# A hybrid attention block: forget gates' logits from unrounded x tiles, and another way for the last keys

### Which function is being tuned?

```python
h = rms_norm(x, norm_mix)                       # x: (512, 2048) float32
proj = h @ w_in                                 # qa, ka, va, qb, kb, vb: 1024 columns each; f_logit: 8
qa, ka = (rms_norm(heads(p, 64), g) for p, g in ((qa, qnorm_diff), (ka, knorm_diff)))
qb, kb = (rms_norm(heads(p, 128), g) for p, g in ((qb, qnorm_fox), (kb, knorm_fox)))
oa = diff_attention(qa, ka, va)                 # softmax(q1 k1) - lam * softmax(q2 k2), 8 heads
log_f_cum = cumsum(log_sigmoid(f_logit + b_forget))
ob = softmax(qb kb / sqrt(128) + log_f_cum[t] - log_f_cum[s], s <= t) @ vb
gates = sigmoid(h @ w_gate + b_gate)
x = x + (g_diff * (oa @ w_branch_diff) + g_fox * (ob @ w_branch_fox)) @ w_out
x = x + relu(rms_norm(x, norm_mlp) @ w_mlp_up) ** 2 @ w_mlp_down
```

### What was edited?

The logits are accumulated from the x tiles as loaded (full float32, gain folded into the weights), by four matmuls behind each unit of the first key block, on four column quarters of 32; an x tile keeps its slot until then. The first tiles are no longer loaded and split in halves, and four warming matmuls stand for three. The last unit of a key block runs tile by tile, so that a bank is kept as soon as it is full. For the last keys the root runs on VectorE, and the scaling on VectorE (two tiles) and ScalarE (two). The order of LAST_KEYS and one count of own units change.

```diff
-OWN_BESIDE = ((0, 0, 0, 0, 0, 0, 0, 1), (3, 4, 4, 4, 4, 4, 4, 4), ...
+OWN_BESIDE = ((0, 0, 0, 0, 0, 0, 0, 1), (3, 3, 4, 5, 4, 4, 4, 4), ...
-LAST_KEYS = ((0, ("k_sums", 3, 0)), (2, ("k_sums", 3, 1)), (0, ("combine", 5)), (0, ("k_scale",)),
-             (5, ("k_turn", 3, 0)), (0, ("k_turn", 3, 1)), (0, ("k_turn", 3, 2)), (0, ("k_turn", 3, 3)),
-             (0, ("scores", 10)), (1, ("scores", 11)), (0, ("combine", 6)), (1, ("combine", 7)))
+LAST_KEYS = ((0, ("k_sums", 3, 0)), (0, ("k_sums", 3, 1)), (0, ("k_scale",)), (6, ("combine", 5)),
+             (1, ("k_turn", 3, 0)), (0, ("k_turn", 3, 1)), (0, ("k_turn", 3, 2)), (0, ("scores", 10)),
+             (0, ("k_turn", 3, 3)), (1, ("scores", 11)), (1, ("combine", 6)), (1, ("combine", 7)))
...
+        if b == 0:
+            steps.append(("f_part", u))
...
-WARMING = 3
+WARMING = 4
...
@@ sync: loads @@
-            first = (("x", 0), x_tiles[0], half_x_loaded), (("kv", 0, 0), stream[0], half_kv_loaded)
-            for item, source, half_loaded in first:
-                sp.dma_start(raw_of(item)[:, 0:N], source[:, 0:N]).then_inc(half_loaded, 16)
-            for item, source, _ in first:
-                sp.dma_start(raw_of(item)[:, N:W], source[:, N:W]).then_inc(loaded(item)[0], 16)
...
                     if kind == "x":
                         sp.wait_ge(x_lo, earlier[1] + 1)
+                        sp.wait_ge(f_used, earlier[1] + 1)
...
@@ scalar @@
+            def k_scale():
+                maps, width = maps_of(KV_BLOCKS - 1)
+                act.wait_ge(newton, RSQRT_STEPS * (VECTOR_ROOTS.index(LAST_SUMS) + 1))
+                for t in (2, 3):
+                    for m in range(maps):
+                        k = k_tok[:, t, width * m:width * (m + 1)]
+                        last = nc.scalar.activation(k, k, ACT.Copy, scale=k_stat[:, 5, maps * t + m:maps * t + m + 1])
+                    last.then_inc(k_scaled, 1)
...
             def kv_keep(g):
-                wait_all(act, used(("kv", g, KV_UNITS - 1)))
...
                 for t in range(TB):
+                    if t < TB - 1:
+                        act.wait_ge(tile_done, (TB - 1) * g + t + 1)
+                    else:
+                        wait_all(act, used(("kv", g, KV_UNITS - 1)))
                     nc.scalar.activation(k_tok[:, t], kv_bank[t][:, :], ACT.Copy).then_inc(kv_kept, 1)
...
@@ vector @@
-                guess_root(v)
+                if step == LAST_SUMS:
+                    rsqrt(step, v)
+                else:
+                    guess_root(v)
...
@@ tensor @@
+                if u == KV_UNITS - 1:
+                    pe.wait_ge(lo_ready, m + 1)
+                    for t in range(TB):
+                        rows = slice(P * t, P * (t + 1))
+                        for i in range(KU):
+                            k, at = KU * u + i, slice(N * i, N * (i + 1))
+                            for part, moving in ((HIGH, hi), (LOW, hi), (HIGH, lo)):
+                                done = nc.tensor.matmul(kv_bank[t][:, :], h_tile(part, k)[:, rows],
+                                                        moving[:, m % RING, at], start=False,
+                                                        stop=(k == DT - 1 and moving is lo))
+                        done.then_inc(tile_done if t < TB - 1 else unit_used, 1)
+                    return
...
-            def f_logits(step):
-                bank = open_scratch(step)
-                pe.wait_ge(wf_ready, 1)
-                for part in (HIGH, LOW):
-                    for k in range(DT):
-                        last = nc.tensor.matmul(bank[0:2 * H, :], wf_st[:, k], h_tile(part, k),
-                                                start=(part == HIGH and k == 0), stop=(part == LOW and k == DT - 1))
-                last.then_inc(filled_of(step), 1)
+            def f_part(u):
+                bank = scratch_of(("f_logits",))
+                if u == 0:
+                    pe.wait_ge(wf_ready, 1)
+                x = raw_of(("x", u))
+                for i in range(KU):
+                    for b in range(2):
+                        at = F_LOW * (2 * i + b)
+                        done = nc.tensor.matmul(bank[at:at + F_LOW, 0:2 * P], wf_st[:, KU * u + i],
+                                                x[:, S * i + 2 * P * b:S * i + 2 * P * (b + 1)], start=(u == 0),
+                                                stop=(u == KV_UNITS - 1))
+                done.then_inc(f_used, 1)
```

More of the change, by code:

```diff
@@ L75 @@
 ROWS_KEPT = 4
-OWN_BESIDE = ((0, 0, 0, 0, 0, 0, 0, 1), (3, 4, 4, 4, 4, 4, 4, 4), (4, 4, 4, 4, 3, 3, 3, 3), (4, 3, 3, 3, 3, 4, 3, 3))
-LAST_KEYS = ((0, ("k_sums", 3, 0)), (2, ("k_sums", 3, 1)), (0, ("combine", 5)), (0, ("k_scale",)),
-             (5, ("k_turn", 3, 0)), (0, ("k_turn", 3, 1)), (0, ("k_turn", 3, 2)), (0, ("k_turn", 3, 3)),
-             (0, ("scores", 10)), (1, ("scores", 11)), (0, ("combine", 6)), (1, ("combine", 7)))
+OWN_BESIDE = ((0, 0, 0, 0, 0, 0, 0, 1), (3, 3, 4, 5, 4, 4, 4, 4), (4, 4, 4, 4, 3, 3, 3, 3), (4, 3, 3, 3, 3, 4, 3, 3))
+LAST_KEYS = ((0, ("k_sums", 3, 0)), (0, ("k_sums", 3, 1)), (0, ("k_scale",)), (6, ("combine", 5)),
+             (1, ("k_turn", 3, 0)), (0, ("k_turn", 3, 1)), (0, ("k_turn", 3, 2)), (0, ("scores", 10)),
+             (0, ("k_turn", 3, 3)), (1, ("scores", 11)), (1, ("combine", 6)), (1, ("combine", 7)))
 def order_of_work():
@@ L132, in order_of_work @@
             steps.append(("stat", q - 1))
-        if q == 8:
-            steps.append(("forget_w",))
+        if q == 1:
+            steps.append(("gains",))
         if b == KV_BLOCKS - 1 and 0 < u <= ROWS_KEPT:
@@ L140, in order_of_work @@
             own_unit()
-        for name, when in (("x_stats", 9), ("lam", 9), ("f_logits", 10), ("f_turn", 12), ("f_sum", 15)):
+        for name, when in (("f_logits", 7), ("x_stats", 9), ("lam", 9), ("f_turn", 12), ("f_sum", 15)):
             if q == when:
@@ L205 @@
 LAST_TILE = ("combine", 7)
+LAST_TURN = ("k_turn", KV_BLOCKS - 1, 3)
 UNDER_RING, UNDER_H, UNDER_K = 2 * RING, 2 * KV_UNITS, 4
@@ L220, in used_up @@
 def used_up(item):
-    if item[0] in ("x", "kv"):
-        m = KV_OF[item if item[0] == "kv" else ("kv", 0, item[1])]
+    if item[0] == "x":
+        return STEP_AT["f_part", item[1]]
+    if item[0] == "kv":
+        m = KV_OF[item]
         return STEP_AT[KV_IN_ORDER[m - AHEAD]] if m >= AHEAD else 0
@@ L256 @@
 assert SCRATCH_OF["ob_turn",] % SCRATCH == 1
-POOL_ROOTS = [s for s in STEPS if s[0] in ("x_stats", "q_norm") or (s[0] == "k_sums" and s[2] == 1)]
-VECTOR_ROOTS = [s for s in STEPS if s[0] in ("oa_norm", "h2_norm")]
+LAST_SUMS = ("k_sums", KV_BLOCKS - 1, 1)
+POOL_ROOTS = [s for s in STEPS if s[0] in ("x_stats", "q_norm") or (s[0] == "k_sums" and s[2] == 1 and s != LAST_SUMS)]
+VECTOR_ROOTS = [s for s in STEPS if s == LAST_SUMS or s[0] in ("oa_norm", "h2_norm")]
 POOL_STEPS = 12
-WARMING = 3
+WARMING = 4
 QT = T // TB
@@ L322, in build @@
                 q_square = sb("q_square", [P, N], F32, early)
-                wf_raw, wf_st = sb("wf_raw", [P, DT, H], F32, early), sb("wf_st", [P, DT, 2 * H], F32R, early)
-                f_two, f_rows = sb("f_two", [P, TB, 2 * H], F32, early), sb("f_rows", [2 * H, S], F32, early)
+                wf_raw, wf_st = sb("wf_raw", [P, DT, H], F32, early), sb("wf_st", [P, DT, F_LOW], F32, early)
+                f_two, f_rows = sb("f_two", [P, 2, P], F32, early), sb("f_rows", [P, 2 * P], F32, early)
                 f_z, f_min, f_abs = (sb(name, [P, TB, H], F32, early) for name in ("f_z", "f_min", "f_abs"))
@@ L354, in build @@
         raw_loaded = [sem(f"raw_loaded{i}") for i in range(RAWS + MORE_RAWS)]
-        (cols_loaded, const_loaded, own_loaded, forget_loaded, gate_bias_loaded, rows_loaded, out_stored) = map(
-            sem, "cols_loaded const_loaded own_loaded forget_loaded gate_bias_loaded rows_loaded out_stored".split())
+        (cols_loaded, const_loaded, own_loaded, forget_loaded, bias_loaded, gate_bias_loaded, rows_loaded, out_stored) = map(
+            sem, "cols_loaded const_loaded own_loaded forget_loaded bias_loaded gate_bias_loaded rows_loaded out_stored".split())
         hi_ready, lo_ready, unit_used = map(sem, "hi_ready lo_ready unit_used".split())
         x_hi, x_lo, rows_hi, rows_lo, squared = map(sem, "x_hi x_lo rows_hi rows_lo squared".split())
-        half_x_loaded, half_kv_loaded, half_hi, half_lo = map(
-            sem, "half_x_loaded half_kv_loaded half_hi half_lo".split())
         own_ready, own_squared, q_zeroed = map(sem, "own_ready own_squared q_zeroed".split())
@@ L365, in build @@
         root_guessed, pool_newton, q_squared, tri_ready = map(sem, "root_guessed pool_newton q_squared tri_ready".split())
+        tile_done = sem("tile_done")
         kv_kept, k_squared, k_summed, k_scaled = map(sem, "kv_kept k_squared k_summed k_scaled".split())
         block_kept, q_scaled, gate_ready = map(sem, "block_kept q_scaled gate_ready".split())
```

(106 more changed lines are left out.)

### What did one profiled run look like?

How to read it: one execution, slowest core, us unless ns; L and a number is a source line. 1 busy time by engine, 2 the same in 40 slices (tenths; PEclk the granted TensorE clock), 3 DMA queues, 4 the chain that set the end, 5 groups by cost and what they waited for, 6 DMA issues and landing times.

```text
span 869.7 us, 8300 instructions; the slowest of 8 cores (860.9 to 869.7 us)
## 1 busy us (share of the span) xinstructions
PE 710.1 (82%) x3500; PEld 352.4 (41%) x3500; DVE 143.9 (17%) x276; ACT 149.9 (17%) x253; POOL 58.8 (7%) x123
## 2 busy tenths in 40 slices
PE   7999999999999979999999756666666666656665
PEld 4875565556656538888333111111111111111111
DVE  3433023433453231100211000000000000000000
ACT  4542024223244224322100000000000000000000
POOL 0003211240130220000000000000000000000000
PEclk8999999999999999999999999999999999999999
DMA  8999588765689998698999999999999999999996
GB/s 254 325 324 327 208 268 275 292 242 211 239 280 308 341 341 270 235 321 297 324 338 343 340 316 344 341 343 321 344 342 344 327 344 345 346 326 340 346 343 234
DMA packets 48758, 268.44 MB, mean 309 GB/s; under 512 B 5712, under 2 KB 5840, under 8 KB 25808
## 3 DMA queue, kind: packets, MB, share of 16 engines
q1 hardware_dynamic: 48720, 267.90, 91.1%
HBM read 267.35 MB, written 0.52 MB: 308 GB/s over the span
## 4 chain that ended last, share of the span: by engine, by line
DMA 49%; PE 41%; issue 6%; POOL 2%; DVE 1%; ACT 1%; SPq 0%; POOLq 0%; ACTq 0%
DMA raw_more<-in_pairs 31%; DMA raw<-in_pairs 15%; PE own_bank L1198 10%; PE kv_bank L1222 7%; PE kv_bank L1163 5%; PE kv_bank L1164 5%; PE kv_bank L1169 5%; PE scratch L1235 3%; DMA raw<-in_stream 3%; PE kv_bank L1198 2%; PE scratch L1250 1%; PE scratch L1274 1%; POOL k_tok L550 1%; PE scratch L1314 0%; POOL k_sq L540 0%
## 5 line engine op out<-in xcount | busy, mean ns | idle before, releaser
L1198 PE MATMUL own_bank<-raw,own_st 128*64 128x512 f32 x432 | 101.8, 601 | 9.2 <-DMA raw<-in_pairs 7.5
L1163 PE MATMUL kv_bank<-hi,h 128*128 128x512 f32 x256 | 104.0, 406 | 4.3 <-ACT hi L760 4.3
L1164 PE MATMUL kv_bank<-hi,h 128*128 128x512 f32 x256 | 101.6, 397 | 0.0
L1198 PE MATMUL own_bank<-raw_more,own_st 128*64 128x512 f32 x208 | 50.0, 603 | 21.1 <-DMA raw_more<-in_pairs 20.2
L1198 PE MATMUL own_bank<-raw_more,u_st 128*64 128x512 f32 x176 | 42.6, 604 | 26.4 <-DMA raw_more<-in_pairs 26.4
L1169 PE MATMUL kv_bank<-lo,h 128*128 128x512 f32 x256 | 63.2, 389 | 0.0
L1198 PE MATMUL kv_bank<-raw_more,u_st 128*64 128x512 f32 x168 | 40.7, 605 | 24.2 <-DMA raw_more<-in_pairs 24.2
L1163 PEld LDWEIGHTS kv_bank<-hi,h 128*128 128x128 f32 x256 | 49.1, 192 | 27.2 <-issue 10.5
L839 DVE TENSOR_TENSOR lo<-raw,hi 128x1024 fp32r<-128x1024 f32 x31 | 38.1, 1229 | 128.6 <-ACT hi L600 128.6
L1198 PE MATMUL kv_bank<-raw_more,own_st 128*64 128x512 f32 x152 | 37.5, 606 | 22.0 <-DMA raw_more<-in_pairs 21.8
L1198 PEld LDWEIGHTS own_bank<-raw,own_st 128*64 128x64 f32 x432 | 27.5, 136 | 67.1 <-issue 48.6
(11 more groups left out here) (219 smaller groups left out, 601.4 us busy)
## 6 DMA issues: line engine op xcount, KB each, us to landing
raw_more<-in_pairs SPq DMA_DIRECT2D x117, 1024.0 KB, 33.0
raw<-in_stream SPq DMA_DIRECT2D x123, 512.0 KB, 8.0
raw<-in_pairs SPq DMA_DIRECT2D x61, 1024.0 KB, 33.0
raw<-in_x_rows SPq DMA_DIRECT2D x8, 512.0 KB, 17.7
raw<-in_x_tiles SPq DMA_DIRECT2D x7, 512.0 KB, 18.0
raw<-in_x_chunks SPq DMA_DIRECT2D x4, 512.0 KB, 8.1
raw_more<-in_stream SPq DMA_DIRECT2D x4, 512.0 KB, 7.6
gates<-in_b_gate SPq DMA_DIRECT2D x2, 512.0 KB, 14.3
```

Of the source, the lines that this page charges most:

```text
L1163: nc.tensor.matmul(kv_bank[t][:, :], h_tile(HIGH, k)[:, rows], high, start=(k == 0), stop=False)
L1164: nc.tensor.matmul(kv_bank[t][:, :], h_tile(LOW, k)[:, rows], high, start=False, stop=False)
L1198: done = nc.tensor.matmul(bank[rows, :], st[:, u], r[:, N * a:N * (a + 1)], start=(u == 0), stop=(u == units - 1))
```

### How fast was the old version?

| | before |
|---|---|
| time, median of 3 (lowest to highest) | 869.5 us (868.92 to 870.14) |
| profiled execution, its own time | 871.45 us |
| its span on the slowest core (core 2) | 869.7 us |
| spans of the eight cores | 860.9 to 869.7 us |
| TensorE busy | 710.1 us (82%) |
| VectorE, ScalarE, GpSimd busy | 143.9, 149.9, 58.8 us |
| bytes moved | 268.44 MB, mean 309 GB/s |
| chain that ended last | DMA 49%, TensorE 41%, issue 6% |

### Faster or slower?

Change in run time: -0.86%.

The changed kernel takes 862.35 us (median of 4 runs, 861.42 to 863.99) against 869.26 us of the kernel before, beside it: a ratio of 0.9914, 95% interval 0.9890 to 0.9938, or 6.9 us less by the medians and 7.5 by the ratio. Some executions are slow, with one die at a lower granted clock and a time some per cent longer: the medians given here count them, while the ratios, and every difference in us that is worked out from a ratio, do not. The spans of its eight cores are 853.7 to 860.4 us (before: 860.9 to 869.7).

What follows compares the result with a forecast made beforehand. TensorE was taken to hold the kernel up to about 457 us, the weight loads behind that. Logits -4, start -0.5 and last keys -4 sum to -8.5; less 1 for held slots, 862.0 us, range 857.5 to 866.0.

Steps and rivals of the forecast that it cites:

- Last keys: Behind the last key unit: tile-wise squares, root off GpSimd and shared scaling remove the 3.5 us wait; -4 us.
- the term for the clock: Behind the wait for the scaled keys: about 0.5 us of the granted clock's 0.87 should vanish too.
- Forget logits: First 50 us: 7.52 us of matmuls go, eight groups on quarters cost 3.6 to 7.2, say 4.5; -4 us.
- Part of the logits' work absorbed by waits for loads: At 50 to 68 us: TensorE's 1.5 us idle, where loads are late, absorbs part of the new groups.
- Start: First matmul perhaps 1 us later, one more warming matmul shortens the idle ahead of it; both together -0.5 us.
- Slots of the x tiles: x tiles hold their slots longer: 1 us taken off the gain; starving the first 90 us might cost some 6.
- nearly whole: Around 348 us the DMA has room, so what the first part gains or loses should reach the end nearly whole.

Runs made afterwards that it cites:

- the first comparison: The whole change timed beside the kernel before: 862.35 us against 869.26 us, ratio 0.9914.

### Why was the prediction right, and which steps missed?

Predicted were 862.0 us, 7.5 us less than the 869.5 of the kernel before; measured were 862.35 us, 6.9 us less than the 869.26 timed beside it. **The main cause is the last keys' way** (tile by tile, root off GpSimd, scaling shared with ScalarE): with that part alone in the kernel before, the time fell by 4.1 us (ratio 0.9953), with the new forget logits alone by 2.5 us (0.9971), and the new start alone made no measurable difference (1.0003, 0.3 us more). The intervals of the first two overlap (2.3 to 5.9 and 0.6 to 4.4 us), but the traces order them: with the whole change the first product of probabilities and values came 6.55 us earlier on the mean of the cores, and 4.7 us of that lie in the stretch behind the last key unit. The three add up to 6.3 us, within the interval of the whole change (5.4 to 9.6 us). The sum came out, but several of its terms did not.

- **Last keys, predicted 4 us: right in mechanism, mis-sized inside.** The wait of TensorE for the scaled keys (3.5 us) vanished as forecast, and the time fell by 4.1 us. But the term for the clock was put at 0.5 us, though the row it was read from, 0.87 over 13 us, loses 1.7 us. With the wait filled by matmuls that nothing needs, TensorE kept its full granted clock (1.00 in place of 0.89 over 16 us), and the path from the last key unit to the first product of probabilities and values was 1.5 us shorter. The whole way fell from 26.1 us (24.6 on the one core whose clock did not drop) to 21.2 on every core: 1.5 us of clock and 3.4 us of waits (6.1 to 2.7). The Trainium skill ("TensorE: Matmul & The Clock Gate", Part 1, "What's actually happening") says that the throttled clock is the default state and that activity releases it; the trace agrees, with 0.89 over the 16 us around the wait and 1.00 once it was filled.

- **Forget logits, predicted 4 us: 2.5 us.** The groups of four matmuls on quarters were put at 0.45 to 0.9 us each, 4.5 us for all eight, against the 7.52 us of the old step. That held: a group took 0.57 us, 4.6 us for eight, so that the four do run side by side. The step that failed is what a group does to the key matmul behind it, put at nothing: 0.43 us in place of 0.24, as its weight load starts only when the group is nearly through. A key unit's period rose from 5.44 to 6.24 us, and from the remainder products of the first key unit to the first own unit the mean over the cores rose from 40.0 to 46.2 us, so that the eight groups cost 6.2 us. The same step shows behind an own unit of the kernel before, so it could have been read there, from its chain of waits (start us, duration us; L1198 are own units, L1267 a float32 matmul of two columns, L1250 transposes, L1163 the key matmul behind):

```profile
68.30 1.08 PE own_bank L1198 x4
69.38 0.43 PE kv_bank L1163
...
78.94 0.22 PE scratch L1267 x2
79.17 0.34 PE kv_bank L1163
...
123.73 1.46 PE scratch L1250 x12
125.19 0.24 PE kv_bank L1163
```

The Trainium skill ("TensorEngine Tiling (Array Packing)", "Key Properties") says that changing the tiling mode drains TensorE. The trace agrees in part: behind transposes on the full array the next key matmul took 0.24 us (at 125.19), behind column tiles 0.43. That the tiling alone does it is not shown: behind the float32 matmul of two columns, on the full array, the key matmul also took longer, 0.34 us (at 79.17).

- **Part of the logits' work absorbed by waits for loads: right in direction.** TensorE's waits for loads from 15 to 110 us (0 to 1.7 us by core, 1.05 on the mean) are gone in the kernel after and with the logits alone. The size is less sure: with the old logits these waits were 0.4 us on the mean both with the last keys' way alone and with the wait for the scaled keys filled, and none with the new start alone.

- **Start, predicted -0.5 us: no difference.** Whole first tiles did bring the first key matmul 1.05 us later, as forecast. The failed step is that the fourth warming matmul would outweigh this. It was sized by the 3 us of lost clock on core 2, the core with the latest start. On the mean of the cores the first key unit took 4.32 us up to its remainder products with the new start alone, against 4.78 and 4.77 in two kernels with the old one (last keys' way alone, and the wait for the scaled keys filled): about 0.45 us came back, more cores having a granted clock of 1.00 there. Another 0.4 us of waits for loads went up to 110 us. At the end of the last key unit nothing of the delay was left, 292.79 us against 292.81 and 292.95. No run has the fourth warming matmul without the whole first tiles, so what each gives by itself stays open.

- **Slots of the x tiles, 1 us taken off for holding them longer: not seen.** With x tiles held until their logits, no core waited for a load from 15 to 110 us.

- **That what is gained ahead of 457 us, where TensorE sets the pace, arrives at the end "nearly whole": right, as far as one profile of each kernel can tell.** In the four kernels with one thing changed the first product of probabilities and values lay between 314.0 and 318.9 us on the mean of the cores, and the span behind it was nearly the same, 543.9 to 544.7 us. The kernels before and after show 545.75 and 546.97 us, so that 1.2 us were given back: 6.55 us earlier there, 5.3 us earlier at the end on the mean of the cores, 6.9 us in the measured time, which goes by the slowest core.

That the sum came out so near is partly luck: the new logits gave 1.5 us less than forecast and the start 0.8 less, and in return the 1 us taken off for slots was not lost.

### What carries over to other kernels?

A wait on TensorE can cost more than its length: here 3.5 us of waiting cost another 1.5 us of the path through the clock behind it. Price small matmuls on parts of the array with the full-width matmul that follows, 0.19 us longer here behind each float32 group on quarters; the kernel's own changes of tiling show the price before any edit. Take starts and other arrivals from all cores: the slowest core of one profile overstated the gain at the first product by 3.5 us.

### What did the runs show of the hardware that was not expected?

In the three other kernels that kept the old logits (last keys' way alone, start alone, wait filled) the granted clock fell to 0.81 in the first key block though TensorE was busy all the time: on all eight cores from about 18 to 23 us on, for some 15 us on cores 0 to 3 and 6 to 8 on cores 4 to 7. Windows of the kernel with the wait filled, core 0:

```profile
16.00:20.00 4.00, 4.00 (x19) 3.31 (x18) 2.54 (x4) 2.40 (x3) 0.00 (x0) 1.00 0.99 315
24.00:32.00 8.00, 8.00 (x32) 6.67 (x31) 2.79 (x4) 4.57 (x7) 0.00 (x0) 0.81 1.00 330
44.00:48.00 4.00, 4.00 (x19) 3.33 (x18) 2.35 (x3) 1.95 (x4) 0.00 (x0) 1.00 1.00 335
```

and of the kernel with the logits alone, core 0:

```profile
24.00:32.00 8.00, 8.00 (x46) 5.46 (x45) 2.95 (x7) 4.53 (x7) 0.00 (x0) 1.00 0.95 330
```

The remainder products of a unit took 2.1 us in place of 1.81 there, and the first own unit came 41.6 us behind those of the first unit, on the mean, where the kernel before without this drop had 40.0. The Trainium skill ("TensorE: Matmul & The Clock Gate", Part 1, "Seeing it yourself") tells of a limiter that takes a whole die to 13/16 of the clock; the value, 0.81, and the cores that share it agree. It says that the limit holds while the load lasts; here the clock came back to 1.00 after 6 to 15 us though TensorE stayed busy. The kernel before and the kernel after did not show it in the profiles of the first comparison. Either the float32 groups between the key units kept the clock up in the kernel with the logits alone, or its profiled execution was only spared. The granted clock of whole executions speaks for the former on cores 0 to 3: its mean was 0.9926 over the 12 executions with the logits alone and 0.9897 over the 31 of the kernel before that count for the ratio, and 0.0029 of 860 us is 2.5 us, where 15 us at 0.81 lose 2.9. On cores 4 to 7 the means are the same (0.9909), so it stays open. If the former holds, part of the 2.5 us of the logits alone came from this, at most 1.6 us less what the waits for loads take up.
